# Second product of the feed-forward passes: its column halves in alternating order from pass to pass

## The edit

The second product no longer begins every pass with column half 0. A pass begins with the half that the pass before it (of the same feed-forward) ended with, and uses that half's six blocks where they still lie in the ring: they are not loaded again, and their buffers are freed after this second use. Only the other half is then loaded, in the last token tile of the first half. The first pass of each feed-forward still loads both halves, and the last one frees both. The residual loads follow the new order.

```diff
@@ -129,6 +129,7 @@
         self.pieces = 0
         self.open = False
         self.lag13 = -1
+        self.passes = 0
         self.chain = []
 
     def group(self, bank=None):
@@ -155,16 +156,24 @@
 
 
 def sequence_2():
-    out = []
+
+
+    out, halves, last = [], [], None
     for kind, s, passes in ((0, 0, 2), (0, 1, 4), (1, 0, 4), (1, 1, 2)):
         for p in range(passes):
-            for dh in range(2):
+            mine = [last[1:]] if last is not None and last[0] == kind else []
+            for dh in ([0, 1] if not mine else [1 - last[1]]):
+                mine.append((dh, len(out)))
                 for k in range(6):
                     out.append((kind, dh, k, s == 0 and p == 0))
-    return out
-
-
-SEQ13, SEQ2 = sequence_13(), sequence_2()
+            last = (kind,) + mine[1]
+            halves.append((kind, mine))
+    keep = [n + 1 < len(halves) and halves[n + 1][0] == halves[n][0] for n in range(len(halves))]
+    return out, [(mine, keep[n]) for n, (kind, mine) in enumerate(halves)]
+
+
+SEQ13 = sequence_13()
+SEQ2, HALVES = sequence_2()
 
 
 class Walk:
@@ -346,13 +355,13 @@
                 yield
         after(p)
         g0 = pl.g
+        halves, kept = HALVES[pl.passes]
+        pl.passes += 1
         tiles = [s * 16 + p * nt + t for t in range(nt)]
         for i in range(2):
-            E.xr_load(g0 + i, ("x" if kind == 0 else "xs", tiles[i], 0), pl)
+            E.xr_load(g0 + i, ("x" if kind == 0 else "xs", tiles[i], halves[0][0]), pl)
         yield
-        for dh in range(2):
-            mb = pl.m
-            pl.m += 6
+        for half, (dh, mb) in enumerate(halves):
             for t in range(nt):
                 g = pl.g
                 pl.g += 1
@@ -363,10 +372,10 @@
                     done = pl.complete() if part == 2 else None
                     if t == 0:
                         for k in (2 * part, 2 * part + 1):
-                            if SEQ2[mb + k][3]:
+                            if SEQ2[mb + k][3] and SEQ2[mb + k][0:3] not in pl.st2:
                                 E.w2_keep(mb + k)
                                 pl.st2[SEQ2[mb + k][0:3]] = mb + k
-                    if t == nt - 1:
+                    if t == nt - 1 and (half == 0 or not kept):
                         for k in (2 * part, 2 * part + 1):
                             pl.free2[mb + k] = ("w2p", 2 * g + part + 1) if part < 2 else ("f_mm", done + 1)
                         if part < 2:
@@ -378,11 +387,11 @@
                 pl.ev += 1
                 pl.free_at[bank] = pl.ev
                 pl.xs.setdefault(tile, {})[dh] = ("s_xr_%d" % (g % RX), 16 * (g // RX + 1))
-                if t == nt - 1:
+                if t == nt - 1 and (half == 0 or not kept):
                     w2_ahead(E, mb + 5 + R2)
-                nx = dh * nt + t + 2
+                nx = half * nt + t + 2
                 if nx < 2 * nt:
-                    E.xr_load(g + 2, ("x" if kind == 0 else "xs", tiles[nx % nt], nx // nt), pl)
+                    E.xr_load(g + 2, ("x" if kind == 0 else "xs", tiles[nx % nt], halves[nx // nt][0]), pl)
                 yield
 
 
```

## The program it belongs to

```python
D_MODEL, BATCH, SEQ, D_FF = 1024, 16, 2048, 2816

def _swiglu(h, w1, w3, w2):
    return (jax.nn.silu(h @ w1) * (h @ w3)) @ w2

x = x + 0.5 * _swiglu(_rms_norm(x, ffn1_norm), ffn1_w1, ffn1_w3, ffn1_w2)
h = _rms_norm(x, mix_norm)
proj = h @ w_in                      # split into attention q, k, v and recurrence q, f, i, g
...                                  # dilated attention, HGRN2 recurrence, concatenated to mixed
x = x + mixed @ w_out
x = x + 0.5 * _swiglu(_rms_norm(x, ffn2_norm), ffn2_w1, ffn2_w3, ffn2_w2)
```

## Where the time went without the edit

| | |
|---|---|
| timed runs, us | 3188.74, 3390.96, 3216.17 (median 3216.17) |
| profiled execution, its own time | 3192.68 us |
| span in the trace (slowest core) | 3190.6 us; the other cores 3154.1 to 3188.6 |
| granted TensorE clock, 8 cores | 0.952 to 0.959 of full |
| PE busy | 2792.5 us (88%) |
| DVE, ACT, POOL busy | 43%, 27%, 12% |
| the chain that ended last | PE 62%, DMA 18%, DVE 7%, issue 4% |
| of it, by line | L605 16%, L598 15%, L615 14%; DMA w2s<-w2b 2% |
| DMA moved | 461.03 MB, of it 404.55 MB by the queue that also loads w13 and w2 |
| loads w2s<-w2b | 100 of 512 KB and 20 smaller |

### Its profile

One profiled execution on the slowest core, in us unless ns is written; L12 is line 12 of the kernel. 1 busy time (PEld: TensorE's weight loads), 2 busy tenths in 40 slices (PEclk: granted clock), 3 DMA queues, 4 the chain that ended last, 5 costly groups with the idle time before them and its releaser, 6 DMA issues.

```text
span 3190.6 us, 47055 instructions; the slowest of 8 cores (3154.1 to 3190.6 us)
## 1 busy us (share of the span) xinstructions
PE 2792.5 (88%) x15832; PEld 1351.9 (42%) x15832; DVE 1362.2 (43%) x2561; ACT 862.4 (27%) x1682; POOL 392.3 (12%) x553
## 2 busy tenths in 40 slices
PE   4998799898998899996577889998999977999999
PEld 2443344444554444442233445444444433444444
DVE  2331342354454427782234334544277733332331
ACT  2120311343343323331223333333233312112110
POOL 1100000213113001111012122130011000000000
PEclk9998899999999999998888999999999988999999
DMA  5977224445555623546876784445254377225313
GB/s 136 189 207 223 88 73 162 156 128 147 137 143 126 167 59 108 173 115 148 235 204 163 182 204 131 133 133 164 47 148 132 105 195 242 97 85 183 116 67 129
DMA packets 222794, 461.03 MB, mean 144 GB/s; under 512 B 68640, under 2 KB 93216, under 8 KB 221920
## 3 DMA queue, kind: packets, MB, share of 16 engines
q1 hardware_dynamic: 190240, 404.55, 40.1%
q0 software_dynamic: 32320, 53.48, 11.3%
HBM read 411.55 MB, written 99.88 MB: 160 GB/s over the span
## 4 chain that ended last, share of the span: by engine, by line
PE 62%; DMA 18%; DVE 7%; issue 4%; POOL 3%; SPq 3%; ACT 1%; DVEq 0%; POOLq 0%; ACTq 0%
PE ps L605 16%; PE ps L598 15%; PE ps L615 14%; PE ps L707 3%; PE ps L642 3%; DMA hTm<-xs 3%; DMA xs<-hTm 3%; POOL stage L1188 2%; DMA stage<-rden 2%; DMA w2s<-w2b 2%; PE ps L719 2%; DMA vsc<-stage 1%; DMA rden<-stage 1%; PE ps L685 1%; DVE stage L1108 1%
## 5 line engine op out<-in xcount | busy, mean ns | idle before, releaser
L615 PE MATMUL ps<-w2s,gT 128*128 128x512 bf16 x2112 | 509.3, 393 | 60.3 <-DMA w2s<-w2b 46.5
L598 PE MATMUL ps<-hT,w13s 128*128 128x512 bf16 x2112 | 515.2, 388 | 49.8 <-DMA w13s<-w13b 28.8
L605 PE MATMUL ps<-hT,w13s 128*128 128x512 bf16 x2112 | 507.9, 384 | 6.3 <-DVE hTm L981 4.4
L956 DVE SCALAR_TENSOR_TENSOR ft<-ft,ps 128x512 f32<-128x512 f32 x352 | 241.4, 686 | 550.1 <-PE ps L605 543.8
L819 ACT ACTIVATE ft<-ps 128x512 f32<-128x512 f32 x352 | 210.2, 597 | 915.7 <-PE ps L598 908.0
L615 PEld LDWEIGHTS ps<-w2s,gT 128*128 128x128 bf16 x2112 | 202.3, 100 | 313.8 <-issue 109.3
L598 PEld LDWEIGHTS ps<-hT,w13s 128*128 128x128 bf16 x2112 | 202.1, 99 | 298.3 <-issue 83.7
L605 PEld LDWEIGHTS ps<-hT,w13s 128*128 128x128 bf16 x2112 | 201.2, 99 | 250.8 <-issue 31.9
L642 PE MATMUL ps<-stage,hTm 128*128 128x384 bf16 x1024 | 192.4, 344 | 49.2 <-DVE stage L1031 17.4
L966 DVE SCALAR_TENSOR_TENSOR xr<-ps,xr 128x512 f32<-128x512 f32 x128 | 88.3, 690 | 344.1 <-PE ps L615 319.1
L1023 DVE TENSOR_TENSOR stage<-stage,cb_sb 128x512 bf16<-128x512 bf16 (+1 forms) x304 | 136.8, 454 | 195.2 <-ACT stage L876 186.8
(11 more groups left out here) (109 smaller groups left out, 2760.5 us busy)
## 6 DMA issues: line engine op xcount, KB each, us to landing
w13s<-w13b SPq DMA_DIRECT2D x220, 512.0 KB, 3.9
w2s<-w2b SPq DMA_DIRECT2D x100, 512.0 KB, 7.0
xt<-xs SPq DMA_DIRECT2D x64, 512.0 KB, 5.3
w13s<-w POOLq DMA_DIRECT2D x44, 512.0 KB, 7.7
w13b<-w13s SPq DMA_DIRECT2D x44, 512.0 KB, 7.6
xr<-x SPq DMA_DIRECT2D x64, 256.0 KB, 4.3
xs<-xr SPq DMA_DIRECT2D x64, 256.0 KB, 2.8
hTm<-xs SPq DMA_DIRECT2D x64, 256.0 KB, 4.9
```

The source lines that it names most:

```text
L598: ins = e.matmul(C.ps[:, bank, :], lhsT=C.w13[n % R13][:, 0, kc, :], rhs=C.hT[th][:, kc, :], start=(kc == 0), stop=(kc == 7))
L605: ins = e.matmul(C.ps[:, bank, :], lhsT=C.w13[n % R13][:, 1, kc, :], rhs=C.hT[th][:, kc, :], start=(kc == 0), stop=(kc == 7))
L615: ins = e.matmul(C.ps[:, bank, :], lhsT=C.gT[t // 4][:, c, (t % 4) * 128:(t % 4 + 1) * 128], rhs=C.w2s[m % R2][:, c % 4, :], start=(c == 0 ...
L956: e.scalar_tensor_tensor(out=C.ft[u % 2][:, :], in0=C.ft[u % 2][:, :], scalar=1.0, in1=C.ps[:, bank, :], op0=ALU.add, op1=ALU.mult).then_i ...
```

## Forecast, written ahead of the run

TensorE was taken as the bound, busy for 88% of the span. About 20 us less waiting for `w13` blocks takes the span from 3190.6 to some 3170 us, about 3182 us as timed; range 3152 to 3220.

## Timing with the edit

The edit saved 1.3% of the run time.

The kernel takes 3160.91 us in the median, against 3216.17 us before. The ratio is 0.9868, with a 95% interval of 0.9824 to 0.9913. The profiled execution took 3152.84 us, with a span of 3151.3 us, 39.3 us less than before. The ratio compares undisturbed executions of both kernels; the medians are over all of them.

The account below looks back on a forecast made before the run.

Parts of the forecast that it names:

- The loads of the middle exchange: Second-product blocks loaded mid-pass, needed at once: exchange unchanged, so most of the second product's 46.5 us of waiting stays.
- The wait for the next first-product block: PE's waits for `w13` blocks delayed by pass-end loads: six waits, 28.8 us in all, about 20 us less.
- let the `w13` block travel alone: At a pass end during mixing, six `w2s` loads ahead of the `w13` load go, leaving it alone; wait before 7.72 us.
- the two longest waits: The two long ones of six `w13` waits, the longest 12.7 us, were to shrink to near nothing.
- The short waits: The short ones among the six `w13` waits were to shrink in part; no separate size given.
- Only that wait would fall: The only saving counted was in PE's waits for `w13` blocks after the removed pass-end loads, about 20 us.
- The way to slower: Mid-pass loads meet other attention transfers: 7 us more in each of eight mixing exchanges, about 3240 us; over 2% slower: 0.03.

## Review

### Why the prediction was right, and where its sum was short

The time lies inside the range and the way was right: 3182 us was forecast with 3152 to 3220, and 3160.91 us was measured, 0.9868 of the time before (0.9824 to 0.9913). The size of the saving was not right: the sum took 20 us off the span, and the span fell by 39.3 us. That the time still lies in the range is owed to the range's width and is partly luck: one term came out too large, and two were missing.

**The cause.** At each end of a pass whose next pass begins with the same column half, six loads of second-product weights, 2.9 MB together, used to be issued just ahead of loads that were needed within microseconds, and delayed them. Five stretches of the program right behind such ends, four first products and the second output projection, became shorter, from 852.0 to 806.3 us together. With the six loads put back at that place in the new order of the halves, the five took 852.5 us and the kernel 0.9958 of the time before. With these loads shrunk to 1 KB at the same place it took 0.9828 of the time before, and the five stretches 814.7 us. With the full loads moved into the next pass's first product the five took 820.5 us, although every byte was moved. So it is the data of these loads at that moment: for the main part not their number, not the order of the halves, and not the total traffic. Some 0.4% of the whole time, by which the kernel with the loads put back was faster than the one before, is not explained. Whether the same loads on another queue would have delayed the urgent ones less was not tried.

**The loads of the middle exchange, halfway through a pass from its first column half to its second, would gain nothing: right.** The waits of the second product for its blocks were 43.0 us before and 45.5 after on the mean of eight cores. All second products together did not become shorter but 7 us longer (946.2 to 953.7), 3 of these in the first pass, ahead of the change. The loads that went were those that nobody waited for directly.

**The wait for the next first-product block would shrink by about 20 us: right in kind, too large.** It fell by 15.8 us on the slowest cores of the two profiles (28.8 to 13.0) and by 13.1 us on the mean of all (26.4 to 13.3). The step that failed was to let the `w13` block travel alone once the six loads were gone, so that the two longest waits would shrink to near nothing. The first of them, 7.72 us, did go. But two 768 KB loads of attention's values still stand ahead of the block there, and it landed 9.06 us after its issue; its wait is gone because it now lands while PE is still at the work on those values, for which it waits 5.17 us (5.03 before). The second, 12.68 us, came about in another way: there the `w13` load was issued late, behind a store whose issue had taken 15.60 us, and landed 6.24 us later. After the change it is issued at once and lands 13.60 us later, so that 3.78 us of waiting are left although no block load is near any more. The timeline of the kernel after shows the load 6.7 us behind a store of attention's values, with two 1 MB loads of GpSimd's queue under way. Which of these delays it was not tried:

```profile
2116.25 0.64 POOL L1215 DMA_DIRECT2D stage<-wi  x1 [2.12 <-PE ps L662]
2116.27 0.37 SPq L1327 DMA_DIRECT2D vsc<-stage  x1
2116.89 0.54 POOL L1216 DMA_DIRECT2D stage<-wg  x1
...
2123.01 0.43 SPq L1266 DMA_DIRECT2D w13s<-w13b  x1
...
2136.75 3.57 PE L607 MATMUL ps<-hT,w13s 128*128 128x512 bf16 x8 [3.78 <-DMA w13s<-w13b]
```

The short waits, which were to shrink in part, came to 8.4 us before and 9.2 after.

**Only that wait would fall: wrong, and this term was left out of the sum.** Other urgent loads stood behind the same six. The norm's input rows at the first pass end came 9.5 us after their issue before and 5.1 us after the change (core 1), and the first products behind the first two pass ends became 7.5 and 7.3 us shorter. The residual rows of the second output projection came 9.3 us after issue before and 3.9 after, and that projection became 11.1 us shorter. These three, 25.9 us, are more than half of the 45.7 us that the five stretches gave. The sum looked only at waits that name a weight block; a wait that names ScalarE or VectorE can be a DMA's one step further back.

**The clock gave some more, and no term of the sum held it.** Of the 45.7 us 34.2 are PE's idle time; 11 us are matmul time. Eight 128x512 matmuls right behind the 7.72 us wait took 3.57 us, at a granted clock of 0.50, the lower of two levels (1.2 GHz); eight at a granted clock of 1.00 (2.4 GHz) took 1.90. In the five stretches PE was busy at the lower level for 72.7 us before and for 48.6 us after (mean of six cores). An estimate from these: the 24.1 us between them would take half as long at the higher level, so 12 us are saved, about the 11 us found. So a wait behind which the clock is down costs more than its own length. "TensorE: Matmul & The Clock Gate" of the Trainium skill says in its Part 1 that the array's clock is 1.2 or 2.4 GHz by how busy it has lately been; the trace agrees: before, over 14.0 us of the pass end with that wait in which PE was busy for 3.83 us, the granted clock was 0.72, and with the loads of 1 KB, over 14.8 us of the same pass end in which it was busy for 11.76 us, it was 1.00.

**The way to slower, longer waits in the middle exchange: it did not come.** On the mean they grew by 2.5 us in all, not by the 7 us in each of eight exchanges that it would have needed.

### What to carry to other kernels

A load that nobody waits for still costs time if it is issued right ahead of loads that somebody waits for, so look at what stands behind it in the queue and at the DMA share of that stretch, not at its own wait. To price its removal, follow all urgent transfers of the next ten to twenty microseconds, those too that reach the matmul through another engine (a norm's input, a residual). If the load can't be avoided, moving it into a quiet stretch is worth most of the same: here 31.5 of 45.7 us.

### What the runs showed of the hardware that had not been expected

How little a load costs that moves little: sixty loads of 1 KB with their semaphore waits, in the same places, left no loss that stands out of the spread (0.9828 of the time before, 0.9736 to 0.9919, against 0.9868 for the kernel without them; 814.7 against 806.3 us in the five stretches), while sixty of mostly 512 KB took back the whole gain of these stretches.

And how long a load is delayed by those ahead of it. A 512 KB `w13` load lands in 3.8 us in the median. At one pass end during mixing it landed, on the mean of eight cores, 11.8 us after its issue before the change, 11.3 with the loads put back, 8.0 after the change and 6.4 with loads of 1 KB. The DMA engines were 100% busy in the first two, at 296 to 319 GB/s. Before (core 2), two of the six block loads had landed when the `w13` load was issued at 1063.57. The loads ahead of it and itself then landed one by one: attention's two at 1065.52 and 1067.71, four blocks at 1069.69, 1071.87, 1073.82 and 1075.59, the `w13` block at 1077.39. "DMA: Bandwidth & Descriptors" of the Trainium skill states, under "Queues, rings and completion order", that each DMA engine takes the descriptors of a ring in order; the trace agrees in that these loads landed in the order in which they were issued.
